# A later place for one block product and four groups of transposes in TensorE's order

**Profile.** The page is one execution under the profiler, slowest core; times in us unless marked ns, Lnnn a source line. Parts: engine busy times, 40 slices in busy tenths (PEclk is TensorE's granted clock), DMA queues, the critical chain, the costliest instruction groups (busy, mean ns, idle before and its releaser), DMA issues.

```text
span 596.7 us, 8680 instructions; the slowest of 8 cores (585.6 to 596.7 us)
## 1 busy us (share of the span) xinstructions
PE 538.3 (90%) x3266; PEld 416.9 (70%) x3266; DVE 398.8 (67%) x685; ACT 326.9 (55%) x532; POOL 266.3 (45%) x221
## 2 busy tenths in 40 slices
PE   2559999999998889998999988999999999999994
PEld 1135778788777768776777766878887888776763
DVE  1798479777978699588999979634544445453432
ACT  3633556655664463576777748353554555455652
POOL 0765334433334257899788853530110102012661
PEclk9779999999999897999999998999999999798997
DMA  8502336534662602413121110212114022202520
GB/s 204 202 0 72 106 109 181 145 120 111 183 178 57 210 18 54 121 38 114 49 56 49 41 43 0 53 52 71 47 41 95 2 78 81 78 1 72 183 99 36
DMA packets 38601, 51.49 MB, mean 86 GB/s; under 512 B 25568, under 2 KB 27040, under 8 KB 38560
## 3 DMA queue, kind: packets, MB, share of 16 engines
q1 hardware_dynamic: 38560, 50.94, 29.1%
HBM read 47.22 MB, written 3.70 MB: 85 GB/s over the span
## 4 chain that ended last, share of the span: by engine, by line
PE 59%; DVE 15%; POOL 9%; ACT 6%; DMA 5%; issue 4%; SPq 1%; DVEq 0%; ACTq 0%; POOLq 0%
PE pp L1562 15%; PE pp L1584 12%; POOL w_lo L625 5%; PE pair L1600 4%; PE pair L1664 3%; PE pair L1931 3%; PE pp L1710 3%; DVE work L1110 3%; PE pair L1791 3%; PE pair L1913 3%; ACT w_hi L731 2%; DMA w_raw<-in_w_q 2%; DMA keys<-in_wab 2%; PE pair L1938 2%; PE pp L1754 1%
## 5 line engine op out<-in xcount | busy, mean ns | idle before, releaser
L625 POOL TENSOR_TENSOR w_lo<-w_raw,w_hi 128x1024 fp32r<-128x1024 f32 x28 | 69.0, 2463 | 167.3 <-ACT w_hi L731 167.2
L1562 PE MATMUL pp<-hT_hi,w_hi 128*128 128x512 f32 x256 | 106.0, 414 | 8.3 <-DVE hT_lo L1118 3.7
L1562 PE MATMUL pp<-hT_hi,w_lo 128*128 128x512 f32 x256 | 101.3, 396 | 0.0
L1562 PE MATMUL pp<-hT_lo,w_hi 128*128 128x512 f32 x256 | 100.6, 393 | 0.0
L1562 PEld LDWEIGHTS pp<-hT_hi,w_hi 128*128 128x128 f32 x256 | 48.7, 190 | 29.5 <-POOL hT_lo L642 8.9
L1331 DVE SCALAR_TENSOR_TENSOR work<-work,eglast,pair 128x128 f32<-128x128 f32 x48 | 16.5, 345 | 72.5 <-PE pair L1938 72.5
L1584 PE MATMUL pp<-hT_hi,w_hi 128*128 128x512 f32 x128 | 56.1, 438 | 2.2 <-DVE work L1174 2.1
L1562 PEld LDWEIGHTS pp<-hT_lo,w_hi 128*128 128x128 f32 x256 | 48.5, 190 | 10.7 <-issue 1.7
L1562 PEld LDWEIGHTS pp<-hT_hi,w_lo 128*128 128x128 f32 x256 | 48.8, 191 | 10.2
L1584 PE MATMUL pp<-hT_hi,w_lo 128*128 128x512 f32 x128 | 55.7, 435 | 0.0
L1584 PE MATMUL pp<-hT_lo,w_hi 128*128 128x512 f32 x128 | 53.5, 418 | 0.0
(11 more groups left out here) (255 smaller groups left out, 1310.6 us busy)
## 6 DMA issues: line engine op xcount, KB each, us to landing
grams<-in_xT SPq DMA_DIRECT2D x8, 512.0 KB, 11.9
w_raw<-in_w_k SPq DMA_DIRECT2D x8, 512.0 KB, 4.4
w_raw<-in_w_z SPq DMA_DIRECT2D x8, 512.0 KB, 4.9
work<-in_w_z SPq DMA_DIRECT2D x8, 512.0 KB, 4.1
work<-gc_rows SPq DMA_DIRECT2D x8, 512.0 KB, 6.0
w_raw<-in_w_x SPq DMA_DIRECT2D x8, 512.0 KB, 4.3
w_raw<-in_w_v SPq DMA_DIRECT2D x8, 512.0 KB, 3.6
w_raw<-in_w_o SPq DMA_DIRECT2D x8, 512.0 KB, 3.6
```

Of the source, the lines that this page charges most:

```text
L625: nc.gpsimd.tensor_tensor(w_lo[buf][:], w_raw[RAWS[unit][0]][:], w_hi[buf][:].bitcast(F32), ALU.subtract).then_inc(lo_split[buf], 1)
L1562: mm = nc.tensor.matmul(dst[:, cols], w[buf][:, d * P:(d + 1) * P], h[:, d, cols], start=(r == 0), stop=(r == PASSES * KT - 1))
```

**Timings so far.**

- median of three runs: 596.36 us
- profiled execution, its own time: 598.27 us
- its span, slowest core (core 7): 596.7 us
- spans of the eight cores: 585.6 to 596.7 us
- PE busy: 538.3 us (90%)
- PEld, DVE busy: 416.9 us (70%), 398.8 us (67%)
- ACT, POOL busy: 326.9 us (55%), 266.3 us (45%)
- mean granted TensorE clock, core 7: 0.959
- PE busy in 422.4 to 448.0 us (25.6 us): 24.57 us, clock 1.00
- PE busy in 499.0 to 528.0 us (29.0 us): 27.18 us, clock 0.88

**Task.**

```python
T = A + jnp.eye(CHUNK)                     # A: strictly lower part of (k_beta k^T) * decay
u = triangular_solve(T, v_beta)            # the kernel builds the inverse of T in blocks of 32, then 64, then 128
w = triangular_solve(T, k_beta * exp(gc))
def step(state, xs):                       # over the chunks
    v_new = u_i - w_i @ state
    o_i = (q_i * exp(gc_i)) @ state + attn_i @ v_new
    state = state * exp(g_last) + (k_i * exp(g_last - gc_i)).T @ v_new
```

**Patch.** In each slot the second `level64` product of the next head moves from gap 8 to gap 9, the two groups of key transposes from gaps 11 and 12 to 13 and 14, and the two groups of value transposes from 16 and 17 to 18 and 19. In a gap, the matmuls of the value projection still come ahead of them. The orders of all the other engines and the number of instructions stay as they are.

```diff
@@ in fill(s, gap)
                         if gap == 5:
                             level64_first(s + 1)
-                        if gap == 8:
+                        if gap == 9:
                             level64_second(s + 1)
-                        if gap == 11:
+                        if gap == 13:
                             key_turn(s + 1, 0)
-                        if gap == 12:
+                        if gap == 14:
                             key_turn(s + 1, 1)
-                        if gap == 16:
+                        if gap == 18:
                             value_turn(s + 1, 0)
-                        if gap == 17:
+                        if gap == 19:
                             value_turn(s + 1, 1)
```

**Effect.** New time over old: 0.9954, so close to no change.

The changed kernel takes 594.13 us (median of 12 runs, 592.23 to 596.13) against 597.92 us of the kernel before on the same chips. The ratio is 0.9954 (95% interval 0.9932 to 0.9976): 2.8 us less, with an interval of 1.4 to 4.1 us. The medians count slow executions as well, of which the kernel before had some, and the ratio leaves them out. The prediction was 594.6 us and a gain of 1.8 us.

What follows compares the result with a forecast made beforehand. TensorE was taken as nearly full, some 25.5 us a middle slot, so only filled idle time counts. Net 0.3 us a slot over six slots, about 1.8 us, turns 596.4 into 594.6 us, between 590.5 and 599.5 us.

Steps and rivals of the forecast that it cites:

- TensorE is nearly full there, and only idle time can be gained: Middle slot of some 25.5 us on TensorE: no work removed, so only two idle gaps, 0.60 and 0.22 us, can be filled.
- The wait ahead of the key transposes only moves: Gaps 11 and 12: the 0.60 us wait for VectorE's copy becomes again 0.6 us at the head's read; nothing gained.
- the marked wait of 0.60 us: TensorE's idle time in the profile rows before the key transposes, waiting for VectorE's L1313 copy.
- a wait that I worked out from when TensorE could issue: At the head's read: TensorE there at about 436.75, waiting until about 437.35 for the state, again 0.6 us.
- The value transposes pay 0.37 us a slot: Gaps 18 and 19, without matmuls: two transpose groups between reads and solve remove the 0.22 us wait and some 0.15 us refilling.
- the marked wait of 0.22 us before the solve: TensorE's idle time in the rows before the solve at 444.58, forecast to go.
- 0.15 us of refilling: Refilling TensorE's array around gaps 18 and 19: some 0.15 us forecast to go along with the 0.22 us wait.
- Empty gap 8 costs 0.05 us: Gap 8 becomes empty, and the solve after it may wait about 0.05 us.
- Six slots at 0.3 us, 1.8 us: Whole kernel: net gain of 0.3 us a slot over six slots, about 1.8 us.
- ScalarE could hold the carry: Later value turn delays ScalarE's solution copy; carry held 0.5 to 1 us in seven slots gives 600 us; expected covered.
- the microsecond that I had assumed: Slack on the carry: issued a good microsecond after ScalarE's solution copy, so the later copy should stay covered.

**Why the prediction was right in its sum and off in several of its terms.**

The main cause of the 2.8 us: the value transposes now stand in two gaps, between reads and a solve, that had held no TensorE work, and there they hide the latency of VectorE. With them moved alone a middle slot took 25.08 us in place of 25.57 us, and with four matmuls of the value projection put into the same gaps instead, and no transpose moved, it took 25.08 us too. The whole change gives 24.94 us.

Waits are counted below from the start of one matmul to the start of the next, with the help of these lines of TensorE in the kernel before (core 7):

```profile
437.61 0.39 PE L1913 MATMUL pair<-work,keys 128*128 128x128 f32 x2
437.75 0.48 PE L1584 MATMUL pp<-hT_hi,w_lo 128*128 128x512 f32 x1
438.07 0.60 PE L1696 MATMUL pp<-consts,keys 128*128 128x128 f32 x4
438.51 0.39 PE L1913 MATMUL pair<-work,keys 128*128 128x128 f32 x2
...
443.75 0.61 PE L1913 MATMUL pair<-work,keys 128*128 128x128 f32 x4
...
444.82 0.47 PE L1584 MATMUL pp<-hT_hi,w_lo 128*128 128x512 f32 x1
```

- **TensorE is nearly full there, and only idle time can be gained.** Right. Busy time of TensorE went from 538.3 to 536.7 us; no operation was added or removed, and the gain is idle time and restarts.
- **The wait ahead of the key transposes only moves.** Right for the most part, with its size off. The key transposes no longer wait for the copy out of PSUM, but the read ahead of them now waits 0.39 us for the state update. Moving them alone took 0.16 us off a middle slot, where I had counted nothing. The step that failed set the marked wait of 0.60 us against a wait that I worked out from when TensorE could issue, and the two are not counted alike. A marked wait begins at the modelled end of the matmul before it, which in the kernel before was 436.51 us for a matmul that started at 436.04 us, while such a matmul in a stream is followed after 0.32 us (437.75 to 438.07 us). Counted from there, TensorE was held 0.76 us before (436.36 to 437.12 us) and 0.55 us after (437.87 to 438.42 us). The restart comes on top: the four transposes behind the wait were followed after 0.49 us, the next four after 0.44 us; in the kernel after, the read behind the wait was followed after 0.25 us, one without a wait after 0.14 us. That makes 0.81 us before and 0.66 us after, 0.15 us apart, next to the 0.16 us measured. The Trainium skill, page "Trainium Kernel Development and Optimization", section "Performance Expectations", calls matmul busy time a bad metric for how close a kernel is to roofline, since matmuls are pipelined; an idle time that starts from their ends is unsafe for the same reason, and this trace agrees, with 0.60 us marked for 0.76 us held.
- **Why it moved.** VectorE runs a 0.74 us tap, the copy and then the state update, in this order. With only the copy put ahead of the tap, and TensorE's order as it was, a middle slot took 24.85 us, 0.72 us less: the key transposes then started 0.36 us after the matmul before them, next to the 0.32 us of a stream. Placed where they were, the key transposes cover the update's latency; the trouble was that they started late.
- **The value transposes pay 0.37 us a slot.** Right in mechanism, too small: 0.49 us. The term was the marked wait of 0.22 us before the solve and 0.15 us of refilling, which no row had shown. Counted from starts, the wait is 0.39 us: four matmuls of 128x128 in a stream are followed after 0.44 us, so that the solve behind the reads of 443.75 us could have started at 444.19 us, and it started at 444.58 us. The restart was 0.10 us: the solve was followed after 0.24 us, and after 0.14 us in the kernel after, where it does not wait. The Trainium skill, page "TensorE: Matmul & The Clock Gate", section "Single matmul latency", counts the drain of the array into the latency of a single bf16 matmul. Here the entry of an fp32 pair is 0.49 us long behind a wait and 0.38 to 0.39 us in a stream; no run separates a drain out of it.
- **Empty gap 8 costs 0.05 us.** Right in the middle slots: with the product moved alone they took 0.03 us more.
- **Six slots at 0.3 us, 1.8 us.** Here the step that failed is the count: the pieces move in seven slots, the sum took six at one price and the seventh at nothing, without a word on the ends of the loop. The sum came near the measured time by luck, as errors in opposite directions met. Slots 1 to 5 gained 0.61 to 0.63 us each, 3.1 us. Slot 6 lost 1.04 us, from 23.12 to 24.16 us. It has no value matmuls, so the product in gap 8 and the value transposes in 16 and 17 were the only work in those gaps. Moved alone, the product cost that slot 0.48 us and the value transposes 0.47 us; with both back in slot 6 only, it took 23.20 us. Slot 0 lost about 0.05 us. At an equal clock that makes 2.0 us, inside the interval of 1.4 to 4.1 us.
- **ScalarE could hold the carry.** It did not. The solution copy ran without idle time ahead of it, from 446.18 to 446.45 us, and the carry started at 446.89 us: 0.44 us of slack, not the microsecond that I had assumed.

Open: the 0.8 us between the slots' 2.0 us and the measured 2.8 us. It is within the interval, and one of the half-clock stretches told of below costs more than that. Also open is why slot 0 took 0.24 us more with the key transposes moved alone and 0.25 us more with the product moved alone, which took back what the value transposes gained there (0.46 us).

**What to carry to other kernels.**

Where one engine works through interleaved chains in a fixed order, lay the filler between a dependent pair and look for gaps that hold nothing: a read, an update and a solve in a row cost more than the marked wait says (0.49 us a slot here for 0.22 us marked), since the wait is counted from a modelled end and the restart comes on top. Before moving work away from a wait, look at what the producing engine runs next; if the next consumer hangs on the same queue, reorder that queue instead (0.72 us a slot here against 0.16 us; no run here joins that with the new place of the value transposes). And check the slots at the ends of the loop, where the other filler is missing: a placement that gained 0.63 us in the middle lost 1.04 us there.

**What the runs showed of the hardware that was not expected.**

TensorE's granted clock fell to 0.50, the lower of its two levels (1.2 GHz), late in this stage, where TensorE is nearly full. In the profiled execution of the kernel before this met four of eight cores in slot 5, which then took 29.5 to 29.8 us in place of 27.03 us, and one of the four again in slot 6 (26.32 us in place of 23.12 us); in the kernel after it met three cores in slot 6 (26.93 us in place of 24.16 us). Stretches of the kernel before on core 7, with the one wait in them, and of the kernel after on core 4 (busy us and count of each engine, then granted clock, DMA share, GB/s):

```profile
504.00:508.00 4.00, 4.00 (x33) 3.35 (x33) 2.44 (x4) 3.00 (x4) 2.04 (x1) 1.00 0.03 3
508.00:512.00 4.00, 2.60 (x13) 1.76 (x12) 3.07 (x9) 2.96 (x5) 0.33 (x1) 0.80 0.37 89
512.00:516.00 4.00, 4.00 (x23) 3.59 (x22) 0.00 (x0) 0.30 (x2) 0.00 (x0) 0.50 0.52 202
```

```profile
509.96 0.49 PE L1913 MATMUL pair<-work,keys 128*128 128x128 f32 x2 [1.40 <-DVE work L1328]
```

```profile
524.00:528.00 4.00, 3.79 (x76) 3.11 (x76) 2.08 (x6) 1.86 (x7) 0.45 (x1) 1.00 0.00 0
528.00:532.00 4.00, 3.88 (x45) 3.44 (x43) 2.23 (x6) 3.00 (x7) 0.71 (x1) 0.60 0.02 4
```

In the kernel before, on each of the four cores, the clock fell within 0.5 us of the end of a wait of 1.4 us for the first state of a head (L1328). In the kernel after, on core 4, no such wait stood ahead: TensorE had been busy for 3.79 of 4 us, about half of that with products of 32x32. The other cores ran the same work and kept the full clock, so what decides it stays open. One such stretch costs 2.5 to 3.2 us, as much as the whole change gains, so slots at the full clock tell kernels of this kind apart much better than whole times.
